# An inference step of a four-layer hybrid trunk: last block in another order, weight chunks spread over a layer, the samples' convolution state loaded early

## The chip, the cores and the metric

The kernel runs as one program on the 8 NeuronCores of a Trainium2 chip. Each core handles one prompt sequence of 2048 rows and 16 of the 128 sample sequences (8 rows each, so 128 rows); the cores exchange nothing and each reads all the weights. The metric is the time on the device, in microseconds, of the slowest core.

## The reference

Layers 0 and 2 are even, 1 and 3 odd. Prompt rows start with empty histories, sample rows with a given state.

```python
def short_conv_mixer(zb, zc, zh, zg, hist, conv_w):
    y, new_hist = causal_depthwise_conv(zc * zh, hist, conv_w)          # 3 taps
    return zb * y * jax.nn.silu(zg), new_hist

def chunk_sgu_mixer(u, v, zg, ln_g, ln_b, w_s, b_s):
    vn = layer_norm(v, ln_g, ln_b)
    ...
    mixed = jnp.einsum("gij,bnjgc->bnigc", wm, vr) + ...                # 128-row chunks
    return u * mixed.reshape(bsz, t, W_C) * jax.nn.silu(zg), vn

def conformer_conv_mixer(za, zb, zg, hist, dw_w, dw_b, ln_g, ln_b):
    glu = za * jax.nn.sigmoid(zb)
    y, new_hist = causal_depthwise_conv(glu, hist, dw_w)                # 31 taps
    y = layer_norm(y + dw_b.astype(y.dtype), ln_g, ln_b)
    return jax.nn.silu(y) * jax.nn.silu(zg), new_hist

def odd_layer(x, hist_d, pre_g, post_g, w_in, w_out, ...):
    h = rms_norm(x, pre_g)
    u, v, gc, za, zb, gd = jnp.split(jnp.einsum("btd,de->bte", h, w_in), 6, axis=-1)
    yc, vn = chunk_sgu_mixer(u, v, gc, ...)
    yd, new_d = conformer_conv_mixer(za, zb, gd, hist_d, ...)
    o = jnp.einsum("bte,ed->btd", jnp.concatenate([yc, yd], axis=-1), w_out)
    return x + rms_norm(o, post_g), new_d, vn
```

An even layer has the same frame, with the short convolution and a pooling over windows of 2, 4, 8 and 16 rows (`c`, `h`, `b`, `ga` and `p`, `gb` in the code). d_model is 1024, each of the six parts 512 wide.

## The kernel before, in words

**Steps.** A layer is nine steps, called blocks here: blocks 0 to 3 and 5 to 8 are 256 prompt rows each, block 4 is the 128 sample rows. `all_steps` lists the 36 of them; `st.prev` and `st.nx` are the neighbours, `st.begins` is block 0, `st.ends` block 8, `st.nx is None` the very last (layer 3, block 8). Features lie on partitions, rows on the free axis. x goes through HBM between layers (`y_p`, `y_s`); six tiles `XT` of 128 rows hold it on the way.

**Engines.** Each engine has a program of its own, written by hand in the order in which it runs, with semaphores between them (`S.name.at(...)` is waited for, `.up(...)` is signalled). `unit_table` hands out three PSUM units of 4 KB per partition in turn, in the order of PE's work (`PESEQ`): a product waits until the one three before it has been read (`unit_free`).

PE runs the input projections (`inproj`, 32 matmuls each; `v_rows` for v), the output projection of the block before (`outproj(st.prev, ti)`, 16 matmuls for each 128 rows), the transposes of the next block's normalised rows (`h_turn`, into HT), the 31-tap convolution (`conv`, 128 small matmuls on WP4), the sums of the layer norm (`ln_mean`, `ln_var`, and `ln_bcast`, which spreads the inverse deviation RST over the partitions) and the mixing inside chunks (`mix`).

The conv module of a block is finished inside the next block: `ln_bcast` on PE, `ln_scale` on DVE, `ln_silu` on ScalarE (ACT), `y_d` on DVE, then the output projection. The last block has no next one, so before the change these stand alone behind its mixing, followed by both output projections.

**The exchange.** For the convolution the gated rows (in `XEB`, 30 rows of history ahead of them) are copied by four SP DMAs into shifted groups in `BIG` (`rv`, line 1146). In a sample block it overlaps the region of the previous block's `y_d`, so SP waits for `S.yd` there. The history of the samples comes from `st_d`: SP loads it as f32 into `BIG[:, 0:1920]` when the previous block's convolution is done (line 1159), and ScalarE's first instruction of the sample block copies it into `XEB` (line 611), ahead of the tanh of zb (line 621).

**Weights.** `RING` has 12 slots of 8 x 512 bf16. The 32 chunks (eight for each layer: six of w_in, two of w_out) are loaded by `load_chunk` on GpSimd's queue (POOL), converted from f32 on the way; chunk n waits until slot n - 12 is no longer used. Before: chunks 8 to 11 in blocks 1 and 2 of layer 0; then in block 8 of a layer the four chunks of the next layer's second half and two more, and another two in the block after. No chunk is left for layer 3 to load.

POOL also computes the powers for all norms: `pre` and `post(st.prev, ti)` for the RMS norms, `v_scale`, `ln_pow`. ScalarE's squares feed them (`pre_square`, `post_square`), DVE applies them (`h_rows`, `post_rows`).

## Time and profile before

| | us |
|---|---|
| median of 3 runs | 1272.09 (1210.25 to 1381.07) |
| the profiled execution | 1221.6 |
| its slowest core (6), first to last instruction | 1220.6 |
| the other cores | 1199.9 to 1220.2 |
| PE busy (matmul) | 1111.8 |
| DVE, ScalarE, POOL busy | 707.1, 475.7, 175.0 |

Times in a timeline count from the span's start. A windows line gives, for a stretch: its length, then busy us and number of instructions of PE, PE's weight loads, DVE, ScalarE and POOL, then the mean granted TensorE clock as a share of the full 2.4 GHz, the mean busy share of the DMA engines and the GB/s they moved. A timeline row gives start, duration, engine, line, operation, tiles and count, and in brackets the idle time ahead of it with what ended it. Ends of matmuls are modelled, and a few matmul records are missing (31 for 32).

### The profile page before, as it was taken

Reading aid. Unit: us, or ns where it says so; the run is one execution under the profiler, and the core shown is the slowest. Engines: PE = TensorE matmul, PEld = TensorE weight load, DVE = VectorE, ACT = ScalarE, POOL = GpSimd, SP = SyncE. Lnnn points to the kernel's source line nnn. Section 1 sums busy time; section 2 is a strip of 40 time slices with the busy share of each in tenths; the row PEclk is TensorE's granted clock in tenths of the full one; section 3 lists DMA queues with packets and bytes.
Section 4 is the critical chain, followed back from the end, with each engine's and each line's share of the span. In section 5 each row is a group of like instructions: output and inputs, shape, how many; then the busy total and the mean of one; then the engine's idle time right before and its main releaser. Section 6 shows DMA issues by size and latency. Waiting matters only on the chain.

```text
span 1220.6 us, 28053 instructions; the slowest of 8 cores (1199.9 to 1220.6 us)
## 1 busy us (share of the span) xinstructions
PE 1111.8 (91%) x10996; PEld 857.8 (70%) x11032; DVE 707.1 (58%) x1041; ACT 475.7 (39%) x761; POOL 175.0 (14%) x334
## 2 busy tenths in 40 slices
PE   3599989999899987999889999999989998799994
PEld 2477777777667765777667777777767776577772
DVE  3377876765445453555466677677635555455544
ACT  2233343343334442445443434333334434245432
POOL 2022110112111110111211213011211111011110
PEclk9799999999899997999999999999989999899997
DMA  9968841228992555234799233212693444724221
GB/s 162 177 148 145 181 141 35 70 89 129 212 222 71 123 141 147 77 109 122 126 178 169 75 96 119 91 64 86 100 208 85 107 133 110 179 75 109 75 70 41
DMA packets 71298, 146.41 MB, mean 120 GB/s; under 512 B 7264, under 2 KB 40928, under 8 KB 71136
## 3 DMA queue, kind: packets, MB, share of 16 engines
q1 hardware_dynamic: 37600, 110.80, 31.5%
q0 software_dynamic: 33568, 33.82, 21.1%
q8 instruction: 89, 1.46, 0.5%
q14 instruction: 41, 0.34, 0.1%
HBM read 115.57 MB, written 40.50 MB: 128 GB/s over the span
## 4 chain that ended last, share of the span: by engine, by line
PE 72%; DMA 11%; DVE 5%; ACT 4%; issue 4%; POOL 2%; SPq 1%; ACTq 0%; DVEq 0%; POOLq 0%
PE U L311 46%; PE U L341 13%; PE U L396 5%; DMA BIG<-XEB 5%; DMA RING<-w_in 3%; PE U L321 3%; PE HT L355 2%; SPq L1146 1%; DMA y_p<-XT 1%; DVE U L704 1%; ACT HB L504 1%; DMA XT<-y_p 1%; ACT BIG L550 1%; DMA XT<-xp 1%; DVE XT L707 1%
## 5 line engine op out<-in xcount | busy, mean ns | idle before, releaser
L311 PE MATMUL U<-H,RING 128*128 128x256 bf16 (+1 forms) x6336 | 689.9, 270 | 17.1 <-DMA RING<-w_in 8.0
L311 PEld LDWEIGHTS U<-H,RING 128*128 128x128 bf16 x6336 | 594.5, 99 | 90.2 <-issue 20.5
L341 PE MATMUL U<-RING,YB 128*128 128x512 bf16 x1070 | 241.7, 384 | 10.8 <-DVE YB L732 10.0
L341 PEld LDWEIGHTS U<-RING,YB 128*128 128x128 bf16 x1088 | 107.3, 99 | 139.6 <-issue 18.8
L704 DVE SCALAR_TENSOR_TENSOR U<-U,SM,GPOST 128x1024 f32<-128x1024 f32 x68 | 87.8, 1291 | 59.7 <-POOL SM L1009 59.2
L492 ACT ACTIVATE H<-HT 128x1024 bf16<-128x1024 bf16 x68 | 69.7, 1026 | 90.4 <-PE HT L355 90.4
L694 DVE SCALAR_TENSOR_TENSOR HB<-XT,SM,GPRE 128x1024 bf16<-128x1024 f32 x68 | 84.5, 1282 | 28.3 <-POOL SM L998 28.3
L521 ACT ACTIVATE T<-U 128x1024 bf16<-128x1024 f32 x68 | 69.5, 1021 | 70.5 <-PE U L341 67.6
L995 POOL TENSOR_SCALAR SM<-SM 128x2 f32<-128x2 f32 (+1 forms) x36 | 8.8, 243 | 609.5 <-ACT HB L504 609.5
L396 PE MATMUL U<-BIG,WP 128*32 128x256 bf16 (+1 forms) x2304 | 70.9, 287 | 23.4 <-DMA BIG<-XEB 21.0
L707 DVE TENSOR_TENSOR XT<-XT,U 128x1024 f32<-128x1024 f32 x68 | 83.1, 1222 | 7.1
L396 PEld LDWEIGHTS U<-BIG,WP 128*32 128x32 bf16 x2304 | 63.0, 105 | 32.1 <-issue 29.2
L504 ACT ACTIVATE HB<-XT 128x1024 bf16<-128x1024 f32 x68 | 71.0, 1045 | 27.4 <-DMA XT<-y_p 16.7
L355 PE MATMUL HT<-IDB,HB 128*128 128x128 bf16 x544 | 43.4, 224 | 37.1 <-DVE HB L694 30.8
L826 DVE SCALAR_TENSOR_TENSOR T<-BIG,PAR,T 128x256 f32<-128x256 f32 (+1 forms) x144 | 56.5, 465 | 28.9 <-ACT T L580 28.9
L355 PEld LDWEIGHTS HT<-IDB,HB 128*128 128x128 bf16 x544 | 35.2, 100 | 49.0 <-issue 45.6
L321 PE MATMUL U<-RING,H 128*128 128x512 bf16 x254 | 59.6, 387 | 7.9 <-DVE T L880 7.1
L874 DVE SCALAR_TENSOR_TENSOR XEB<-T,U 128x1024 bf16<-128x1024 f32 (+1 forms) x18 | 21.0, 1165 | 67.2 <-ACT T L621 67.2
L580 ACT ACTIVATE T<-BIG,PAR 128x256 f32<-128x256 f32 (+1 forms) x72 | 29.9, 485 | 74.6 <-DVE BIG L812 74.6
L621 ACT ACTIVATE T<-U 128x1024 f32<-128x1024 f32 (+1 forms) x18 | 17.5, 973 | 101.5 <-PE U L311 97.4
L321 PEld LDWEIGHTS U<-RING,H 128*128 128x128 bf16 x272 | 26.9, 99 | 36.0 <-issue 8.7
L663 ACT ACTIVATE BIG<-U,PAR 128x256 f32<-128x256 f32 (+1 forms) x72 | 27.3, 462 | 59.9 <-PE U L396 59.9
(88 smaller groups left out, 864.4 us busy)
## 6 DMA issues: line engine op xcount, KB each, us to landing
y_p<-XT SPq DMA_DIRECT2D x64, 512.0 KB, 3.6
RING<-w_in POOLq DMA_DIRECT2D x24, 1024.0 KB, 26.5
XT<-y_p SPq DMA_DIRECT2D x48, 512.0 KB, 5.0
BIG<-XEB SPq DMA_DIRECT2D x64, 287.0 KB, 5.2
XT<-xp SPq DMA_DIRECT2D x16, 512.0 KB, 5.4
RING<-w_out POOLq DMA_DIRECT2D x8, 1024.0 KB, 40.0
BIG<-XEB SPq DMA_DIRECT2D x8, 608.0 KB, 10.8
GPRE<-norm_pre SPq DMA_DIRECT2D x4, 512.0 KB, 7.4
```

Of the source, the lines that this page charges most:

```text
L311: ins = pe.matmul(u4(st, name)[:, g, :], lhsT=RING[:, slot(st, c), k, g * 128:(g + 1) * 128], rhs=H[:, st.si % 2, k, 0:st.n], start=(k == ...
L321: ins = pe.matmul(un(st, "v")[:, ti * 512:(ti + 1) * 512], lhsT=H[:, st.si % 2, k, ti * 128:(ti + 1) * 128], rhs=RING[:, slot(st, 3), k, : ...
L341: ins = pe.matmul(un(st, name)[:, hf * 512:(hf + 1) * 512], lhsT=YB[:, k, ti * 128:(ti + 1) * 128], rhs=RING[:, slot(st, 6 + hf), k, :], s ...
L355: ins = pe.transpose(out=HT[:, k, :], in_=HB[:, ti, k * 128:(k + 1) * 128], identity=IDB[:, :])
L396: ins = pe.matmul(u4(st, "conv")[32 * j:32 * j + 32, J, :], lhsT=WP4[:, m_, q, :], rhs=rhs, start=(m_ == 0), stop=(m_ == 7), tile_position ...
L492: return a.activation(out=out, in_=in_, func=AF.Copy)
L504: a.activation(out=HB[:, ti, :], in_=XT[:, q % NX, :], func=AF.Square, scale=1.0 / 32.0, accum_out=MSP[:, ti:ti + 1]).then_inc(*S.msp.up(( ...
L521: a.activation(out=YSQ[:, :], in_=un(st, "out%d" % ti), func=AF.Square, scale=1.0 / 32.0, accum_out=MSO[:, ti:ti + 1]).then_inc(*S.mso.up( ...
L694: v.scalar_tensor_tensor(out=HB[:, ti, :], in0=XT[:, q % NX, :], scalar=RSP[:, ti:ti + 1], in1=GPRE[:, :], op0=ALU.mult, op1=ALU.mult).the ...
L704: v.scalar_tensor_tensor(out=o, in0=o, scalar=RSO[:, ti:ti + 1], in1=GPOST[:, :], op0=ALU.mult, op1=ALU.mult).then_inc(*S.og.up((st.si, ti)))
L707: v.tensor_tensor(out=x, in0=x, in1=o, op=ALU.add).then_inc(*S.xn.up((st.si, ti)))
L826: v.scalar_tensor_tensor(out=Y3[:, g], in0=SX[:, g, :, k:k + T], scalar=CAW[:, i, k, g:g + 1], in1=Y3[:, g], op0=ALU.mult, op1=ALU.add).th ...
```

## The change

1. The last block has an order of its own on PE, ScalarE, DVE and POOL: the conv module's work comes as early as it can, the output projections of the block before are put behind it, and scale, silu and product are done in halves of 128 rows (`ln_scale_half`, `ln_silu_half`, `y_d_half`). Its y goes into the idle half of `H` (`y_in`), since `YB` is still being read.
2. `load_chunk`: block 8 loads four chunks, blocks 2, 5, 6 and 7 one each, for the next layer.
3. The samples' conv state is loaded in block 1, by POOL, as bf16, into a region that nothing else uses in blocks 1 to 3 (`STD`); ScalarE copies it at the end of block 3 (`sample_history`).
4. In odd sample blocks one `h_turn` stands before `conv`, and its copy to `H` before the bias.
5. In the first block of layer 2, DVE does `ln_scale(st.prev)` before the pooling.

```diff
 PESEQ = {"even": ("p", "c", "h", "ga", "O0", "O1", "b", "gb", "mix"),
          "odd": ("za", "zb", "gc", "v", "O0", "O1", "conv", "u", "gd", "mix"),
+         "odd last": ("za", "zb", "gc", "v", "u", "conv", "gd", "mix", "O0", "O1"),
...
     for st in steps:
-        for name in PESEQ["even" if st.par == 0 else "odd" if st.kind == "p" else "odd samples"]:
+        for name in PESEQ["even" if st.par == 0 else "odd samples" if st.kind == "s" else "odd" if st.nx is not None else "odd last"]:
...
+    STD = BIG[:, 2304:3264].bitcast(BF16)
...
+    def y_in(st):
+
+        return YB if st.nx is not None else H[:, (st.si + 1) % 2, :, :]
...
+                    if st.nx is not None:
+                        pe.wait_ge(*S.yd.at(st.si))
+            if st.nx is None:
+                pe.wait_ge(*S.yd.at((st.si, ti)))
             name = "out%d" % ti
             unit_free(st, name)
             for hf in range(2):
                 if st.begins:
                     pe.wait_ge(*RINGS[slot(st, 6 + hf)].at(st.chunk0 + 6 + hf))
                 for k in range(8):
-                    ins = pe.matmul(un(st, name)[:, hf * 512:(hf + 1) * 512], lhsT=YB[:, k, ti * 128:(ti + 1) * 128],
+                    ins = pe.matmul(un(st, name)[:, hf * 512:(hf + 1) * 512], lhsT=y_in(st)[:, k, ti * 128:(ti + 1) * 128],
                                     rhs=RING[:, slot(st, 6 + hf), k, :], start=(k == 0), stop=(k == 7))
-            ins.then_inc(*S.pp.up((st.si, name)))
+                if hf == 1:
+                    ins.then_inc(*S.pp.up((st.si, name)))
+                else:
+                    ln_bcast(halfway)
...
+            v_rows(st)
+            if st.nx is None:
+                inproj(st, 4)
+                conv(st)
+                inproj(st, 5)
+                ln_mean(st)
+                spatial(st)
+                outproj(st.prev, 0)
+                ln_var(st)
+                outproj(st.prev, 1, halfway=st)
+            else:
+                outproj(st.prev, 0)
+                outproj(st.prev, 1)
+            if st.nx is None:
+                pass
+            elif st.kind == "p":
+                conv(st)
+                h_turn(st.nx, 0)
+                inproj(st, 4)
+                ln_mean(st)
+                h_turn(st.nx, 1)
+                inproj(st, 5)
+                ln_var(st)
+            else:
+                inproj(st, 4)
+                inproj(st, 5)
+                h_turn(st.nx, 0)
+                conv(st)
+                h_turn(st.nx, 1)
+            if st.nx is not None:
...
-        ln_bcast(steps[-1])
...
+        def ln_silu_half(st, ti):
+
+            YN = yn4(st)[:, :, ti * 128:(ti + 1) * 128]
+            a.wait_ge(*S.yn.at((st.si, ti)))
+            for g in range(4):
+                ins = a.activation(out=YN[:, g, :], in_=YN[:, g, :], func=AF.Silu, scale=CLG[:, st.i, g:g + 1],
+                                   bias=CLB[:, st.i, g:g + 1])
+            ins.then_inc(*S.yn1.up((st.si, ti)))
...
+        def sample_history(st):
+
+            a.wait_ge(*S.xe_in.at(st.si))
+            a.wait_ge(*S.rv.at(st.prev.si))
+            a.wait_ge(*S.gh.at(st.prev.si))
+            a.activation(out=xe_hist(st)[:, :, :, 0:30], in_=STD.rearrange("p (g s e) -> p g s e", g=4, s=16),
+                         func=AF.Copy, scale=2.0).then_inc(*S.xeh_a.up(st.si))
...
-            if st.kind == "s":
-                a.wait_ge(*S.xe_in.at(st.si))
-                a.wait_ge(*S.rv.at(st.prev.si))
-                a.wait_ge(*S.gh.at(st.prev.si))
-                a.activation(out=XE[:, :, :, 0:30], in_=BIG[:, 0:1920].rearrange("p (g s e) -> p g s e", g=4, s=16),
-                             func=AF.Copy, scale=2.0).then_inc(*S.xeh_a.up(st.si))
...
+            if st.nx is None:
+                bias_d(st)
                 gd_silu(st)
-            a.wait_ge(*S.pp.at((st.si, "conv")))
-            if st.prev.par == 1:
-                a.wait_ge(*S.yd.at(st.prev.si))
-            elif st.l == 1:
-                a.wait_ge(*S.bias.at("all"))
-            for g in range(4):
-                ins = a.activation(out=YN[:, g, :], in_=u4(st, "conv")[:, g, :], func=AF.Identity, bias=CDB[:, i, g:g + 1])
-            ins.then_inc(*S.yn0.up(st.si))
-            h_evac(st.nx, 0)
-            h_evac(st.nx, 1)
-            if st.kind == "p":
                 ln_square(st)
-                gd_silu(st)
                 ln_dev(st)
+                post_square(st.prev, 0)
+                for ti in range(2):
+                    ln_silu_half(st, ti)
+                post_square(st.prev, 1)
+            else:
+                post_square(st.prev, 0)
+                post_square(st.prev, 1)
+                if st.kind == "s":
+                    gd_silu(st)
+                    h_evac(st.nx, 0)
+                bias_d(st)
+                if st.kind == "p":
+                    h_evac(st.nx, 0)
+                h_evac(st.nx, 1)
+                if st.kind == "p":
+                    ln_square(st)
+                    gd_silu(st)
+                    ln_dev(st)
+                if st.nx.kind == "s":
+                    sample_history(st.nx)
...
+        def ln_scale_half(st, ti):
+
+            half = slice(ti * 128, (ti + 1) * 128)
+            YN = yn4(st)[:, :, half]
+            v.wait_ge(*S.lnb.at(st.si))
+            v.wait_ge(*S.ysq.at(st.si))
+            v.tensor_tensor(out=YN, in0=YN, in1=ML[:, half].unsqueeze(1).broadcast_to([128, 4, 128]), op=ALU.mult).then_inc(
+                *S.yn.up((st.si, ti)))
+
+        def y_d_half(st, ti):
+            half = slice(ti * 128, (ti + 1) * 128)
+            v.wait_ge(*S.yn1.at((st.si, ti)))
+            v.wait_ge(*S.sgd.at(st.si))
+            y_free(st)
+            v.tensor_tensor(out=y_in(st)[:, 4:8, half], in0=yn4(st)[:, :, half], in1=sgd4(st)[:, :, half], op=ALU.mult).then_inc(
+                *S.yd.up((st.si, ti)))
...
+            ln_scale(st.prev)
...
@@ -896,16 +976,20 @@
             v.wait_ge(*S.mv.at((st.si, st.nt - 1)))
             v.scalar_tensor_tensor(out=NMR[:, 0:st.nt], in0=MV[:, 0:st.nt, 0], scalar=-1.0, in1=RS[:, 0:st.nt], op0=ALU.mult,
                                    op1=ALU.mult).then_inc(*S.nmr.up(st.si))
-            h_rows(st.nx)
-            post_rows(st.prev, 0)
-            post_rows(st.prev, 1)
-            if st.kind == "s":
+            if st.nx is None:
                 gate(st)
-            v.wait_ge(*S.yn0.at(st.si))
-            v.tensor_copy(out=g4(st, YBF), in_=yn4(st)).then_inc(*S.ybf.up(st.si))
-            if st.kind == "p":
+                bf_copy(st)
                 ln_center(st)
-                gate(st)
+            else:
+                h_rows(st.nx)
+                post_rows(st.prev, 0)
+                post_rows(st.prev, 1)
+                if st.kind == "s":
+                    gate(st)
+                bf_copy(st)
+                if st.kind == "p":
+                    ln_center(st)
+                    gate(st)
             v.wait_ge(*S.pp.at((st.si, "mix")))
             if st.begins:
...
@@ -922,7 +1006,13 @@
             v.wait_ge(*S.mt.at(st.si))
             v.wait_ge(*S.gm.at(st.si))
             y_free(st)
-            v.tensor_tensor(out=YB[:, 0:4, 0:st.n], in0=g4(st, T0), in1=G, op=ALU.mult).then_inc(*S.ym.up(st.si))
+            v.tensor_tensor(out=y_in(st)[:, 0:4, 0:st.n], in0=g4(st, T0), in1=G, op=ALU.mult).then_inc(*S.ym.up(st.si))
+            if st.nx is None:
+                for ti in range(2):
+                    ln_scale_half(st, ti)
+                for ti in range(2):
+                    y_d_half(st, ti)
+                    post_rows(st.prev, ti)
             if st.kind == "s":
...
@@ -1051,33 +1139,27 @@
         p.wait_ge(*S.setup.at("all"))
         pre(steps[0])
         for st in steps:
-            n0 = st.chunk0 + NSLOT
-            if st.begins and st.l:
-                n0 = st.chunk0 - 8 + NSLOT
             if st.par == 1 and st.prev.kind == "s":
                 ln_pow(st.prev)
             pre(st.nx)
             if st.ends:
                 for c in range(4):
-                    load_chunk(n0 + c)
+                    load_chunk(st.chunk0 + NSLOT + c)
             if st.par == 1:
                 v_scale(st)
             post(st.prev, 0)
+            if st.nx is None:
+                ln_pow(st)
             post(st.prev, 1)
-            if st.si in (1, 2):
-                load_chunk(6 + 2 * st.si)
-                load_chunk(7 + 2 * st.si)
-            if st.begins and st.l:
-                load_chunk(n0 + 6)
-                load_chunk(n0 + 7)
-            if st.ends:
-                load_chunk(n0 + 4)
-            if st.par == 1 and st.kind == "p":
+            if st.b in (2, 5, 6, 7):
+                load_chunk(st.chunk0 + 8 + (2, 5, 6, 7).index(st.b))
+            if st.par == 1 and st.kind == "p" and st.nx is not None:
                 ln_pow(st)
-            if st.ends:
-                load_chunk(n0 + 5)
             if st.si == 11:
                 pool_weights(1)
+            if st.par == 1 and st.b == 1:
+                p.wait_ge(*S.d.at(st.prev.prev.si))
+                p.dma_start(out=STD, in_=st_d[st.i]).then_inc(*S.xe_in.up(st.si + 3, 16))
             if st.par == 0 and 1 <= st.b <= 4:
                 taps(st.l + 1, 2 * st.b - 2)
                 taps(st.l + 1, 2 * st.b - 1)
...
-            if st.par == 1 and st.nx is not None and st.nx.kind == "s":
-                q.wait_ge(*S.pp.at((st.si, "conv")))
-                q.dma_start(out=BIG[:, 0:1920], in_=st_d[st.i]).then_inc(*S.xe_in.up(st.nx.si, 16))
```

PE in the last block, from the v rows on (L311 is `inproj`, L321 `v_rows`, L341 `outproj`, L396 `conv`, L406 `ln_mean`, L416 `ln_var`, L468 `mix`, L427 `ln_bcast`), before:

```order
L321 MATMUL U<-RING,H 128x512 x16
L341 MATMUL U<-RING,YB 128x512 x32
L396 MATMUL U<-BIG,WP 32x256 x128
L311 MATMUL U<-H,RING 128x256 x32
L406 MATMUL ML<-T,MEANB 128x256 x4
L311 MATMUL U<-H,RING 128x256 x32
L416 MATMUL ML<-MEANB,T 128x1 x8
L468 MATMUL U<-WMT,DVN 128x128 x8
L427 MATMUL ML<-IDENT,SM 128x128 x2
L341 MATMUL U<-RING,YB 128x512 x32
```

And after (`inproj` is now L317, `v_rows` L327, `outproj` L350, `conv` L408, `ln_mean` L418, `ln_var` L428, `mix` L452, `ln_bcast` L439):

```order
L327 MATMUL U<-RING,H 128x512 x16
L317 MATMUL U<-H,RING 128x256 x32
L408 MATMUL U<-BIG,WP 32x256 x128
L317 MATMUL U<-H,RING 128x256 x32
L418 MATMUL ML<-T,MEANB 128x256 x4
L452 MATMUL U<-WMT,DVN 128x128 x8
L350 MATMUL U<-RING,YB 128x512 x16
L428 MATMUL ML<-MEANB,T 128x1 x8
L350 MATMUL U<-RING,YB 128x512 x8
L439 MATMUL ML<-IDENT,SM 128x128 x2
L350 MATMUL U<-RING,YB 128x512 x8
L350 MATMUL U<-RING,H 128x512 x32
```

The 32 matmuls of `outproj` for the block before moved from ahead of the convolution to behind the mixing, and the broadcast now stands in the middle of their second half; u moved ahead of the convolution.

PE in sample block 4 of layer 1, from the output projections of the block before (`h_turn` is L355), before:

```order
L321 MATMUL U<-RING,H 128x512 x8
L341 MATMUL U<-RING,YB 128x512 x32
L311 MATMUL U<-H,RING 128x128 x64
L396 MATMUL U<-BIG,WP 32x128 x128
L355 MATMUL HT<-IDB,HB 128x128 x16
L468 MATMUL U<-WMTS,DVN 128x128 x4
L311 MATMUL U<-H,RING 128x256 x32
```

And after (`h_turn` L367):

```order
L350 MATMUL U<-RING,YB 128x512 x32
L317 MATMUL U<-H,RING 128x128 x64
L367 MATMUL HT<-IDB,HB 128x128 x8
L408 MATMUL U<-BIG,WP 32x128 x128
L367 MATMUL HT<-IDB,HB 128x128 x8
L452 MATMUL U<-WMTS,DVN 128x128 x4
L317 MATMUL U<-H,RING 128x256 x32
```

One of the two transposes of the next block's rows moved ahead of the convolution. On ScalarE the row of the state's copy keeps its place between the variance of block 3 and the tanh of block 4; what moved is the load that it waits for.

POOL from the end of layer 0 through block 0 of layer 1, before (L986 is a chunk, L995 and L998 `pre`, L1017 and L1020 `v_scale`, L1006 and L1009 `post`, L1026 and L1029 `ln_pow`):

```order
L986 DMA RING<-w_in 128x8x512 x2
L995 TENSOR_SCALAR SM<-SM 128x2
L998 TENSOR_TENSOR SM<-SM 128x2
L1017 TENSOR_SCALAR SM<-MV 128x2
L1020 TENSOR_TENSOR SM<-SM 128x2
L1006 TENSOR_SCALAR SM<-SM 128x1
L1009 TENSOR_TENSOR SM<-SM 128x1
L1006 TENSOR_SCALAR SM<-SM 128x1
L1009 TENSOR_TENSOR SM<-SM 128x1
L986 DMA RING<-w_in 128x8x512 x2
L1026 TENSOR_SCALAR SM<-SM 128x2
L1029 TENSOR_TENSOR SM<-SM 128x2
```

And after (`pre` L1083 and L1086, `v_scale` L1105 and L1108, `post` L1094 and L1097, `ln_pow` L1114 and L1117):

```order
L1083 TENSOR_SCALAR SM<-SM 128x2
L1086 TENSOR_TENSOR SM<-SM 128x2
L1105 TENSOR_SCALAR SM<-MV 128x2
L1108 TENSOR_TENSOR SM<-SM 128x2
L1094 TENSOR_SCALAR SM<-SM 128x1
L1097 TENSOR_TENSOR SM<-SM 128x1
L1094 TENSOR_SCALAR SM<-SM 128x1
L1097 TENSOR_TENSOR SM<-SM 128x1
L1114 TENSOR_SCALAR SM<-SM 128x2
L1117 TENSOR_TENSOR SM<-SM 128x2
```

The two chunks ahead of block 0 and the two within it are gone. The same ten rows follow for block 1, and behind them the load of the state.

## Rows read from the trace of the kernel before

**Rows 1.** the page of core 6: head, and chain that ended last.
```profile
span 1220.6 us, 28053 instructions; the slowest of 8 cores (1199.9 to 1220.6 us)
...
PE 72%; DMA 11%; DVE 5%; ACT 4%; issue 4%; POOL 2%; SPq 1%; ACTq 0%; DVEq 0%; POOLq 0%
```

**Rows 2.** the cores: span and mean granted TensorE clock.
```profile
core 5: 1209.7 us, clock 0.972
...
core 7: 1220.2 us, clock 0.967
```

**Rows 3.** windows of core 6, a block each.
```profile
93.15:122.34 29.19, 29.14 (x245) 23.21 (x244) 21.31 (x33) 12.04 (x19) 7.50 (x10) 1.00 0.80 146
290.43:333.21 42.78, 36.94 (x371) 27.72 (x371) 15.88 (x22) 13.75 (x21) 5.92 (x11) 0.92 1.09 209
333.21:370.21 37.00, 34.30 (x379) 26.12 (x377) 19.10 (x24) 15.24 (x26) 4.15 (x10) 1.00 0.93 213
370.21:404.19 33.98, 33.93 (x378) 25.93 (x377) 19.00 (x24) 15.28 (x26) 4.14 (x10) 1.00 0.35 94
615.84:650.48 34.64, 31.27 (x250) 23.97 (x249) 25.60 (x44) 13.68 (x24) 7.65 (x11) 0.95 1.00 151
650.48:684.50 34.02, 30.97 (x245) 23.95 (x244) 21.82 (x34) 12.16 (x19) 5.64 (x8) 0.95 0.76 166
880.07:920.50 40.43, 36.14 (x373) 27.35 (x373) 15.89 (x22) 13.81 (x21) 3.26 (x8) 0.92 0.99 220
1161.30:1220.56 59.26, 42.83 (x397) 29.16 (x396) 27.02 (x34) 16.52 (x30) 5.61 (x14) 0.86 0.19 57
```

**Rows 4.** the same on core 1, layer 3 block 0.
```profile
875.40:909.50 34.10, 33.71 (x375) 25.74 (x374) 15.74 (x22) 13.93 (x21) 3.26 (x8) 1.00 1.03 255
```

**Rows 5.** the exchange's line, last block.
```profile
L1146 SPq DMA_DIRECT2D BIG<-XEB x4: 564/1058/1863, 1171.6 to 1174.4; - x4
...
DMA to landing us min/median/max: 4.0/5.3/5.5
```

**Rows 6.** timeline of PE, last block: start us, duration us.
```profile
1175.68 7.07 PE L341 MATMUL U<-RING,YB 128*128 128x512 bf16 x32
1182.68 3.70 PE L396 MATMUL U<-BIG,WP 128*32 128x256 bf16 x128
...
1196.65 0.68 PE L427 MATMUL ML<-IDENT,SM 128*128 128x128 f32 x4 [2.10 <-POOL SM L1029]
1203.25 8.95 PE L341 MATMUL U<-RING,YB 128*128 128x512 bf16 x31 [5.92 <-DVE YB L732]
```

**Rows 7.** the exchange's line, layer 1 block 0.
```profile
L1146 SPq DMA_DIRECT2D BIG<-XEB x4: 604/666/691, 300.1 to 302.2; - x4
...
  PE U L396: 4.0, 1
...
DMA to landing us min/median/max: 9.8/11.0/12.9
```

**Rows 8.** timeline of DVE, layer 2 block 0.
```profile
628.47 1.22 DVE L723 TENSOR_TENSOR BIG<-BIG,ML 128x1024 f32<-128x1024 f32 x1
```

**Rows 9.** timeline of PE, layer 2 block 0.
```profile
619.78 10.64 PE L311 MATMUL U<-H,RING 128*128 128x256 bf16 x96
633.79 8.54 PE L341 MATMUL U<-RING,YB 128*128 128x512 bf16 x31 [3.37 <-DVE YB L732]
```

**Rows 10.** timeline of ScalarE, layer 1 block 4.
```profile
442.93 1.81 ACT L611 ACTIVATE XEB<-BIG 128x1920 bf16<-128x1920 f32 x1 [4.44 <-DMA BIG<-st_d]
```

**Rows 11.** timeline of PE, layer 1 block 4.
```profile
440.52 3.74 PE L311 MATMUL U<-H,RING 128*128 128x128 bf16 x64
447.21 2.92 PE L321 MATMUL U<-RING,H 128*128 128x512 bf16 x7 [2.95 <-DVE T L880]
...
466.73 3.60 PE L396 MATMUL U<-BIG,WP 128*32 128x128 bf16 x128 [5.49 <-DMA BIG<-XEB]
...
474.67 6.45 PE L311 MATMUL U<-H,RING 128*128 128x256 bf16 x32 [1.15 <-ACT H L492]
```

61 lines of the change are left out of this document (34 added, 27 removed).

## The prediction

> **What bounds the kernel now.** First the head of the page and the cores: the profiled execution took 1221.6 us, its slowest core spans 1220.6, and that span is TensorE (PE) work, which holds 72% of the chain that ended last [rows 1]. Cores 6 and 7 end last; core 5 ends 11 us earlier [rows 2]. So the time falls only where PE waits or runs at the lower clock. I therefore cut the span of core 6 into blocks with the windows view, each from the first input projection of one block to that of the next [rows 3]. The reader is to see that most blocks are flawless: an odd-layer block takes 33.98 us with PE busy 33.93 of them at full clock, an even one 29.19 with 29.14. Everything to be won lies in the blocks that are longer. Those this change touches are: layer 1 block 0 (42.78) and block 1 (37.00); layer 2 block 0 (34.64) and block 1 (34.02); the sample blocks of layers 1 and 3; and the last block with its tail (59.26). Layer 3 block 0 (40.43 on core 6, 34.10 on core 1 [rows 4]) is a yardstick, since before it only four weight chunks are loaded, not eight.
>
> **Weight chunks.** Before, chunks 12 to 19 and 20 to 27 are queued around the starts of layers 1 and 2; the windows there have a DMA share of 0.76 to 1.09. After, four stay at the boundary and the other four go one each into blocks 2, 5, 6, 7.
> What is hurt by the queue is the exchange BIG<-XEB that builds the shifted copies for the convolution, which SP issues. Undisturbed, as in the last block, its four DMAs start at 1171.6 to 1174.4 and land at most 5.5 us later, at 1179.9 [rows 5], while PE comes to the convolution at 1182.7, without a wait [rows 6]: 2.8 us of slack. In layer 1 block 0 the last of the four starts at 302.2 and needs 12.9 us, to 315.1, and the convolution waited 4.0 us [rows 7].
> Block 1 of layer 1 has no weights in flight after the change: 37.00 - 33.98 = 3.0 us saved. Block 0 still has its four: the exchange meets the same first chunks, so its 4 us wait stays. What may go is the disturbance behind it. The bounds are 0 and 42.78 - 34.10 = 8.7; on the same core layer 3 block 0, with four chunks, took 2.35 less than this one, so I take 1.5, near that row.
> Block 1 of layer 2 (34.02 against 29.19) lost time because the rows of x for a later block were stored and loaded behind weights (PE's wait there ends with a transpose whose row was late). Chunks 26 and 27, issued within block 0, are what is still in flight then, and they move: 4.8 us saved, on cores 6 and 7 that is (bounds 0 and 4.8).
> The moved chunks themselves I cost at nothing. They are issued behind the second post-norm scale of their block, some 23 us into it (where POOL has them in the boundary blocks too), and the next exchange begins 10 us into the following block (1171.6 after 1161.3). Layer 0 has two chunks issued together at the end of block 1 already, and block 2, into which they run (93.15 to 122.34, DMA share 0.80), took 29.19 us at full clock [rows 3]. Cover gone, the price is that of the first rival.
>
> **Layer 2 block 0.** DVE's scaling by the inverse deviation now comes ahead of the pooling work. Before, it ran at 628.47 [rows 8], although PE's broadcast stands ahead of the 96 matmuls that begin at 619.78, so was there by 620. Behind it come ScalarE's silu and the product, and PE's output projection began at 633.79 after 3.37 us of waiting and took 8.54 us [rows 9] for what takes 7.07 at full clock [rows 6]. After: scaling at 620 to 621.3, pooling 0.5 us later (done by 629, since the scaling at 628.47 stood behind it), silu meanwhile, product of 1.2 us to 630.3. PE comes at 619.78 + 10.64 = 630.4. So the wait and the slow clock go: 3.37 + 1.47 = 4.8 us. What is late next is the product itself, by less than 0.3 us.
>
> **Sample blocks (layers 1 and 3, block 4).** Before, ScalarE waited 4.44 us for the conv state, copied it for 1.81 us from 442.93 on, until 444.7, and only then did tanh [rows 10]. PE had given tanh its input zb by 442.4: it is the first of the two projections that take 3.74 us from 440.5 [rows 11]. After, the state lies there three blocks earlier and the copy runs at 438.5 to 440.3, in the 4.44 us in which ScalarE now idles; tanh starts at 442.5, 2.1 us sooner. Behind it hang both waits of PE: the 2.95 us before the v rows (zb x za must be formed to free the unit), of which some 0.8 stays, and the exchange, which SP issues only once the previous block's silu and product are done, both queued behind that tanh. So the convolution starts 2.1 us sooner, at 464.6. In layer 3 the same wait was 4.11 us, so 3.3 there.
> Second part: after the convolution PE did both transposes and ScalarE bias, copy, copy, so 7.94 us passed from 466.73 to 474.67. Now one transpose and one copy lie inside the wait for the exchange. Bias ends at start + 4.9, one copy of 1.0 follows: 6.0. That is 1.9 us saved each time. The projection at 474.67 took 6.45 us where 3.5 is full clock, so the lower clock stood over it; with fewer waits I give back 1.0 each, between 0 and those 2.9. Sum: 2.1 + 1.9 + 1.0 and 3.3 + 1.9 + 1.0 = 11.2 us. On a core where the state came in time only the last two terms remain: 5.8 for both.
> The load itself moves from SP to POOL, as it converts to bf16. It is issued behind the deviation's power of block 1, about 2 us into block 2, 8 us ahead of the next exchange; on SP's queue before, ScalarE's wait for it was all that showed. The 2.8 us of slack covers what reaches into the exchange: nothing.
>
> **Last block.** Before, PE had nothing between the mixing matmuls (end 1194.55) and the last output projection but the broadcast: waits of 2.10 and 5.92 us, then 8.95 us for 31 matmuls at the lower clock [rows 6]. After, the order on PE is: u, convolution, gd, mean, mixing, previous output projection 0, variance, previous projection 1 with the broadcast halfway, then the two last projections. From the end of the v rows (1175.68): u 3.5 (10.64 for three [rows 9]) to 1179.2; the exchange lands at 1179.9 [rows 5], a new wait of 0.8; convolution 3.65, gd 3.5, mean and mixing 0.9 to 1188.0; projection 0 3.5, variance 0.2, half of projection 1 1.75 to 1193.5. The broadcast needs ScalarE's copy, but POOL's power now stands behind post(prev, 0), which waits for ScalarE's square of projection 0: 1192.2 + 1.2 (square), + 0.9 + 1.0 on POOL: 1195.6, a new wait of 2.2. Broadcast 0.5, second half 1.75: 1197.9. Scale, silu and product of half the columns (0.7, 1.65 and 0.7 us with their hand-overs) end at 1200.2, a wait of 2.3. Two projections of 3.5: 1207.2, against 1212.2 before: 5.0 saved, and the tail behind it (square, power, two DVE rows, store: 8.35 us) stays. Three waits of that size may call the lower clock again: 1.7 us for a stretch like that of block 0 of layer 2. Taken: 3.5, between 0 and 5.0.
>
> **Sum.** 3.0 + 1.5 + 4.8 + 4.8 + 11.2 + 3.5 = 28.8. 1221.6 - 28.8 = 1192.8, so **1193 us**, 2.3% less. The other cores lose their own part of this, without the 4.8 of layer 2 block 1, from 1211 at most, so they end near 1188: core 6 or 7 still decides.
>
> **Rivals.**
> (1) *The moved chunks become the new wait*, the case that ends slower. Each of 12 blocks would hold its successor up as the boundaries do: 4.8 us in even layers (eight times) and 6.4 in layer 1 (40.43 - 33.98, four times), 64 us: 1257. It overtakes the gain from six blocks on, and from ten or more it is slower by over 2%. For it: the exchange took 12.9 us beside weights and 5.5 without. Against: layer 0's block 2 lost nothing to two chunks, and a chunk issued 23 us into a block of 34 has 21 us before the next exchange. Chance 0.05.
> The Trainium skill ("DMA: Bandwidth & Descriptors", Queues, rings and completion order) states that each DMA engine takes turns between its queues packet by packet. By that alone an exchange beside one weight queue would take twice its 5.5 us, 11.0, and the convolution of layer 1 block 0 would have waited 2.1 us, not 4.0; the trace has 12.9, so the rule is somewhat short here. With it a block of layer 1 would lose 4.5 in place of 6.4, and this rival would come to 1249.
> (2) *The gain stops half way*: the samples' exchange is bound by its own issue and landing and the state waits were short, and the last block pays the low clock. Then samples give 5.8, the last block 0, layer 2 block 1 nothing if other traffic did it: 28.8 - 5.4 - 3.5 - 4.8 = 15.1: 1206. Chance 0.25.
> (3) *It doesn't do what it says*: neither state nor chunks were what was waited for, and only layer 2 block 0 is repaired: 1217. Chance 0.07.
> (4) *More goes than I count*: layer 1 block 0 falls to 34.1 as on core 1 in layer 3 (7.2 beyond my 1.5), and layer 3 block 0 too if cores drift apart: 1186 to 1180. Chance 0.13.
>
> **Chances and range.** My own case, 1187 to 1199, has 0.50, of which 0.10 lies above 1197.2. Two per cent is about what a measurement of this kernel can tell from no change. Faster by more: 0.40 + 0.13 = 0.53; within: 0.10 + 0.25 + 0.07 = 0.42; slower: 0.05. At the level of the profiled execution the range is 1178 to 1212. But the three runs shown spread from 1210 to 1381, with a median 50.5 us above that execution; the same saving from that median gives 1243, so the range reaches there.
>
> **What would show it.** Right: layer 1 block 1 near 34.0, layer 2 blocks 0 and 1 near 29.5, no ScalarE wait for the state, tanh right behind zb, about 6 us from a sample's convolution to the next block, and three PE waits of 1 to 2.5 us in the last block in place of 2.1 and 5.9. Wrong: waits of PE for BIG<-XEB in layer 1 blocks 3, 6, 7, 8, or even blocks 3, 6, 7, 8 above 29.2; or a convolution of the last block that waits far more than 1 us.

## The result, and the profile after

The changed kernel takes 1193.66 us, the median of four runs (1191.6 to 1212.57); the kernel before, run beside it, 1242.86 (1210.25 to 1381.07). The ratio is **0.985** [0.983, 0.987]: 18 us or 1.5% less, within 2%. In some runs the cores of one die ran at a lower clock than the others and the run took longer; the ratio leaves these out (of before it keeps 1210.25 and 1213.62), and the profiled execution of after is one of them (cores 0 and 1), so core 6 is read here, as before. The prediction's 1193 us was met, its 2.3% was not: it subtracted 28.8 us from an execution of 1221.6.

The page's head and chain (of core 0, against [rows 1]), then the cores (against [rows 2]):

```profile
span 1211.5 us, 28100 instructions; the slowest of 8 cores (1182.8 to 1211.5 us)
...
PE 78%; DMA 8%; DVE 4%; issue 3%; ACT 3%; POOL 2%; SPq 1%; ACTq 0%; DVEq 0%; POOLq 0%
```
```profile
core 0: 1211.5 us, clock 0.957
...
core 5: 1186.0 us, clock 0.979
core 6: 1186.1 us, clock 0.984
core 7: 1187.6 us, clock 0.984
```

Cores 6 and 7, 11 us behind core 5 before, now end with it. The windows of core 6, a block each, as in [rows 3] (window, us, busy us of PE, PEld, DVE, ACT, POOL, then clock, DMA share, GB/s): layer 0 block 2; layer 1 blocks 0, 1, 4 (samples) and 5; layer 2 blocks 0 and 1; layer 3 block 0; last block with tail.

```profile
92.14:121.34 29.20, 29.15 (x246) 23.19 (x245) 21.31 (x33) 11.94 (x19) 6.20 (x9) 1.00 0.29 63
289.26:329.24 39.98, 35.05 (x373) 26.55 (x372) 16.06 (x22) 13.92 (x21) 3.26 (x8) 0.96 1.01 222
329.24:363.23 33.99, 33.94 (x379) 25.94 (x377) 19.00 (x24) 15.24 (x26) 4.14 (x10) 1.00 0.41 105
...
430.76:463.92 33.16, 24.05 (x355) 18.36 (x354) 16.61 (x23) 15.17 (x27) 3.98 (x10) 0.90 0.62 149
463.92:495.05 31.13, 30.74 (x366) 24.44 (x367) 15.69 (x23) 13.76 (x24) 4.16 (x9) 1.00 0.52 105
602.00:633.23 31.23, 29.75 (x251) 23.48 (x249) 25.21 (x44) 13.69 (x24) 4.88 (x8) 1.00 0.50 105
633.23:662.42 29.19, 29.14 (x245) 23.20 (x244) 22.18 (x34) 11.92 (x19) 5.24 (x8) 1.00 0.32 103
857.81:896.86 39.05, 35.02 (x374) 26.73 (x373) 16.07 (x22) 13.82 (x21) 3.26 (x8) 0.96 1.04 223
...
1131.40:1186.11 54.71, 40.92 (x396) 28.59 (x396) 27.24 (x36) 17.74 (x34) 5.62 (x14) 0.97 0.21 62
```

Against [rows 3], 37.00 has become 33.99, 34.64 31.23, 34.02 29.19, 59.26 54.71: the blocks that the prediction named did fall. Layer 1 block 0 keeps most of its excess (39.98), and so does layer 3 block 0 (39.05). The exchange's line in layer 1 block 0 (against [rows 7]) and in the last block (against [rows 5]):

```profile
L1228 SPq DMA_DIRECT2D BIG<-XEB x4: 604/634/687, 299.1 to 301.1; - x4
...
  PE U L408: 2.9, 1
...
DMA to landing us min/median/max: 9.2/10.5/11.8
```
```profile
L1228 SPq DMA_DIRECT2D BIG<-XEB x4: 568/1045/1868, 1141.7 to 1144.5; - x4
...
  PE U L408: 0.9, 1
...
DMA to landing us min/median/max: 4.1/5.5/5.7
```

PE in the last block (against [rows 6]; in brackets its wait and who ended it): the predicted three waits of 0.8, 2.2 and 2.3 us are there, as 0.89, 2.31 and 2.06, and the two last projections run at full clock.

```profile
1150.33 3.70 PE L408 MATMUL U<-BIG,WP 128*32 128x256 bf16 x128 [0.89 <-DMA BIG<-XEB]
...
1166.20 0.68 PE L439 MATMUL ML<-IDENT,SM 128*128 128x128 f32 x4 [2.31 <-POOL SM L1117]
...
1170.68 7.07 PE L350 MATMUL U<-RING,H 128*128 128x512 bf16 x31 [2.06 <-DVE H L809]
```

PE in layer 2 block 0 (against [rows 9]): the projection has no wait and full clock, but the transpose behind it now waits for DVE's pre-norm product HB. HB comes 3.1 us sooner in the block than before (21.4 us into it, 24.5 before), but it still stands behind the product of layer 1's conv module and the short convolution on DVE.

```profile
616.86 6.85 PE L350 MATMUL U<-RING,YB 128*128 128x512 bf16 x31 [0.27 <-issue]
624.91 0.61 PE L367 MATMUL HT<-IDB,HB 128*128 128x128 bf16 x8 [1.21 <-DVE HB L751]
```

ACT, then PE, in layer 1's sample block (against [rows 10] and [rows 11]): the state is copied without a wait, and 6.07 us pass from the convolution's start at 457.85 to the next block at 463.92, where 7.94 did.

```profile
431.40 1.81 ACT L659 ACTIVATE XEB<-BIG 128x1920 bf16<-128x1920 bf16 x1
435.70 0.60 ACT L672 ACTIVATE T<-U 128x512 f32<-128x512 f32 x1 [2.49 <-PE U L317]
```
```profile
438.12 1.67 PE L327 MATMUL U<-RING,H 128*128 128x512 bf16 x7 [0.84 <-DVE T L960]
...
457.85 3.60 PE L408 MATMUL U<-BIG,WP 128*32 128x128 bf16 x128 [5.45 <-DMA BIG<-XEB]
...
463.92 3.65 PE L317 MATMUL U<-H,RING 128*128 128x256 bf16 x32 [1.14 <-ACT H L519]
```

### The profile page after: what moved, and what is told of

Same layout as the page of the kernel before. It is cut to its first block, busy times and chain, and to the rows that moved or that the text cites. A ratio compares the mean times of both kernels' runs of the same rounds, so it can differ in the third digit from the quotient of the medians.

```text
span 1211.5 us, 28100 instructions; the slowest of 8 cores (1182.8 to 1211.5 us)
## 1 busy us (share of the span) xinstructions
PE 1121.4 (93%) x10995; PEld 862.2 (71%) x11032; DVE 707.3 (58%) x1043; ACT 476.2 (39%) x765; POOL 175.4 (14%) x336
## 4 chain that ended last, share of the span: by engine, by line
PE 78%; DMA 8%; DVE 4%; issue 3%; ACT 3%; POOL 2%; SPq 1%; ACTq 0%; DVEq 0%; POOLq 0%
PE U L317 49%; PE U L350 14%; PE U L408 5%; PE U L327 4%; DMA BIG<-XEB 3%; DMA RING<-w_in 3%; PE HT L367 2%; ACT HB L531 1%; DMA XT<-xp 1%; DVE U L761 1%; SPq L1228 1%; PE ML L439 1%; PE U L391 1%; PE ML L418 1%; DVE XT L764 1%
## 5 line engine op out<-in xcount | busy, mean ns | idle before, releaser
L317 PE MATMUL U<-H,RING 128*128 128x256 bf16 (+1 forms) x6336 | 692.1, 270 | 18.4 <-DMA RING<-w_in 6.3
L317 PEld LDWEIGHTS U<-H,RING 128*128 128x128 bf16 x6336 | 595.2, 99 | 92.6 <-issue 22.1
L350 PE MATMUL U<-RING,YB 128*128 128x512 bf16 x1038 | 236.3, 386 | 1.9 <-DVE YB L793 0.5
L350 PEld LDWEIGHTS U<-RING,YB 128*128 128x128 bf16 x1056 | 104.2, 99 | 126.8 <-issue 19.7
L1083 POOL TENSOR_SCALAR SM<-SM 128x2 f32<-128x2 f32 (+1 forms) x36 | 8.6, 240 | 601.8 <-ACT HB L531 601.8
L408 PE MATMUL U<-BIG,WP 128*32 128x256 bf16 (+1 forms) x2304 | 74.0, 296 | 21.5 <-DMA BIG<-XEB 20.5
L408 PEld LDWEIGHTS U<-BIG,WP 128*32 128x32 bf16 x2304 | 64.7, 108 | 33.0 <-issue 28.8
L367 PE MATMUL HT<-IDB,HB 128*128 128x128 bf16 x544 | 43.9, 226 | 31.7 <-DVE HB L751 30.4
L367 PEld LDWEIGHTS HT<-IDB,HB 128*128 128x128 bf16 x544 | 35.8, 101 | 41.7 <-issue 38.2
L327 PE MATMUL U<-RING,H 128*128 128x512 bf16 x254 | 60.6, 393 | 2.7 <-DVE T L960 1.7
L327 PEld LDWEIGHTS U<-RING,H 128*128 128x128 bf16 x272 | 27.2, 100 | 31.8 <-issue 10.2
## 6 DMA issues: line engine op xcount, KB each, us to landing
RING<-w_in POOLq DMA_DIRECT2D x24, 1024.0 KB, 15.3
```

What stands on the lines that cost most here:

```text
L317: ins = pe.matmul(u4(st, name)[:, g, :], lhsT=RING[:, slot(st, c), k, g * 128:(g + 1) * 128], rhs=H[:, st.si % 2, k, 0:st.n], start=(k == ...
L327: ins = pe.matmul(un(st, "v")[:, ti * 512:(ti + 1) * 512], lhsT=H[:, st.si % 2, k, ti * 128:(ti + 1) * 128], rhs=RING[:, slot(st, 3), k, : ...
L350: ins = pe.matmul(un(st, name)[:, hf * 512:(hf + 1) * 512], lhsT=y_in(st)[:, k, ti * 128:(ti + 1) * 128], rhs=RING[:, slot(st, 6 + hf), k, ...
L367: ins = pe.transpose(out=HT[:, k, :], in_=HB[:, ti, k * 128:(k + 1) * 128], identity=IDB[:, :])
L408: ins = pe.matmul(u4(st, "conv")[32 * j:32 * j + 32, J, :], lhsT=WP4[:, m_, q, :], rhs=rhs, start=(m_ == 0), stop=(m_ == 7), tile_position ...
```

## Experiments

Ratios are to the kernel before, run on the same chip; "median" of a block is over the eight cores, cut as in the windows above. With one chip's ratio uncertain by 0.002 to 0.005, the blocks often tell more than the ratio.

**The kernel before again (g2).** No edit.

> The kernel before, unchanged, in a second execution. Theory A (the waits that the prediction's sum was made from belong to the kernel): layer 2 block 1 takes 34 us on the cores that end last, layer 3 block 0 40, and the execution ends near 1220. Theory B (they belong to that execution: the sum took the slowest core of one run as if all of its waits were always on the path): layer 2 block 1 takes 29.2 to 31 on most cores, layer 3 block 0 34 to 36, no core has both long, and the slowest core spans 1204 to 1214.

1208.9 us, cores from 1200.9 to 1207.8: theory B. Core 6 again, layer 1 block 1, layer 2 block 1 and layer 3 block 0:

```profile
332.13:369.49 37.36, 34.30 (x378) 26.11 (x377) 19.09 (x24) 15.24 (x26) 4.15 (x10) 1.00 0.94 208
...
645.41:674.61 29.20, 29.15 (x246) 23.22 (x245) 21.41 (x34) 11.94 (x19) 5.64 (x8) 1.00 0.83 181
870.00:904.98 34.98, 33.56 (x374) 25.62 (x373) 16.05 (x22) 13.83 (x21) 3.26 (x8) 1.00 1.01 242
```

The 34.02 and 40.43 of [rows 3] are gone from the same core of the same kernel. Block 1 of layer 2 was long on one core in eight here (33.2, core 2). This is one execution more; over all six executions profiled with the old chunk schedule (before, g2, e2, e3, e4, f3) 6 cores of 48 took over 33 us there, and none of 56 in the seven with the moved chunks and the boundary unchanged.

**Each part alone, on the kernel before.** e1 has only the chunk schedule:

```
-            if st.begins and st.l:
-                load_chunk(n0 + 6)
-                load_chunk(n0 + 7)
-            if st.ends:
-                load_chunk(n0 + 4)
+            if st.b in (2, 5, 6, 7):
+                load_chunk(st.chunk0 + 8 + (2, 5, 6, 7).index(st.b))
 ...
```

> The kernel before with the chunk schedule of after alone (four chunks in block 8, one each in blocks 2, 5, 6, 7). Theory A, the prediction's sum: 9.3 us less than before (layer 1 block 1 3.0, block 0 1.5, layer 2 block 1 4.8). Theory B, the sum was made on a core and an execution whose waits the undisturbed runs do not have: 3 to 5 us less, all of it in layer 1 block 1, since cores 0 to 5 showed no wait in layer 2 block 1. Theory C, the moved chunks cost what the boundary ones did: slower by 10 us or more. In the trace layer 1 block 1 should take 34.0 us on every core.

0.9977 [0.9953, 1.0002], 2.8 us, near theory B. Medians: layer 1 block 1 38.1 to 34.0, block 0 40.5 to 40.1, layer 2 block 1 29.6 to 29.2, and layer 3 block 0 up, 35.1 to 36.9. e2 has only the last block's new order and half-width steps:

```
+         "odd last": ("za", "zb", "gc", "v", "u", "conv", "gd", "mix", "O0", "O1"),
```

> The kernel before with the last block's order alone. Theory A: 3.5 us less. Theory B: 4.6 us less, as core 6 showed in the trace of after (50.9 to 46.3), since this part doesn't hang on other cores or DMAs. If the time is the maximum over cores and another core is held elsewhere, the same gain shows, as every core has this block.

0.9975 [0.9948, 1.0003]; last block and tail 59.4 to 56.2, 3.2 us, near theory A. Theory B took core 6 of the changed kernel; here all eight cores had 3.4 or 6.8 us at the lower clock ahead of the last projections, and seven took 56.1 to 56.4, one 54.4. e3 has only the samples' part:

```
+                h_turn(st.nx, 0)
                 conv(st)
-                h_turn(st.nx, 0)
 ...
+                p.dma_start(out=STD, in_=st_d[st.i]).then_inc(*S.xe_in.up(st.si + 3, 16))
```

> The kernel before with the state's early bf16 load and the moved transposes alone. Theory A: 11.2 us less. Theory B: 7 to 9 us less: 1.9 and about 1 to 2 of the clock for each of the two blocks, and only 1 to 2 us of state wait on cores where the state came nearly in time. No wait of ScalarE for the state in the trace.

0.9878 [0.9826, 0.9931]; the four sample blocks together 139.5 to 130.4, so 9.1 us (0.0075): theory B by the blocks, while the interval of the ratio holds 9.1 us and theory A's 11.2 alike. e4 has only this:

```
+            ln_scale(st.prev)
             v.wait_ge(*S.px.at(st.si))
 ...
-            ln_scale(st.prev)
             y_d(st.prev)
```

> The kernel before with ln_scale(st.prev) ahead of the pooling in layer 2's first block alone. Theory A: 4.8 us less. Theory B: 3.3 us less, as the trace of after shows (34.6 to 31.2), because something else is late next in that block by 1.2 to 1.5 us. The other parts of the trace stay as before.

0.9971 [0.9949, 0.9994]; layer 2 block 0 34.6 to 31.3, 3.3 us, theory B.

**The state late again (e8)**, on the changed kernel: SP loads it behind the convolution of block 3, and ScalarE copies it at the sample block's head.

```
-                p.dma_start(out=STD, in_=st_d[st.i]).then_inc(*S.xe_in.up(st.si + 3, 16))
+                q.wait_ge(*S.pp.at((st.si, "conv")))
+                q.dma_start(out=BIG[:, 0:1920], in_=st_d[st.i]).then_inc(*S.xe_in.up(st.nx.si, 16))
```

> The changed kernel, but the samples' convolution state is loaded and copied as in the kernel before (float32, by SP, after the convolution of the block before, copied ahead of tanh). Theory A (the prediction's terms 2.1 + 3.3 us for the early state): blocks 4 of layers 1 and 3 together take 5.4 us longer than in the changed kernel on the median of the cores (33.2 + 33.5), ratio to before 0.9895. Theory B (that wait was long only on the core and in the execution that the prediction read; elsewhere it moves little): the two blocks take 1 to 3 us longer together, ratio 0.986 to 0.988, and the wait for the state differs from core to core by over 1.5 us.

0.9892 [0.9858, 0.9926]; the sample blocks take 2.7 us more, not 5.4. ACT waits as [rows 10] has it, PE's two waits in the block follow:

```profile
439.52 1.81 ACT L659 ACTIVATE XEB<-BIG 128x1920 bf16<-128x1920 f32 x1 [4.17 <-DMA BIG<-st_d]
```
```profile
443.43 1.89 PE L327 MATMUL U<-RING,H 128*128 128x512 bf16 x8 [2.31 <-DVE T L960]
...
463.53 3.31 PE L408 MATMUL U<-BIG,WP 128*32 128x128 bf16 x128 [5.61 <-DMA BIG<-XEB]
```

By the ratio alone theory A (0.9895) fits; the sample blocks, the only ones that the edit touches, say theory B. ScalarE's wait is there on every core (5.9 to 10.2 us for the two blocks together in the kernel before), but of very different length (2.7 to 6.6 us in layer 1 here), and PE's wait ahead of the v rows is 1.5 to 1.9 us shorter each time. On core 6 it grows by 1.47 us (2.31 for 0.84), the convolution's by 0.16, and the block by 1.55. That is what 4.17 us of ScalarE are worth.

**The transposes back behind the convolution (f4)**, on the changed kernel:

```
-                h_turn(st.nx, 0)
                 conv(st)
+                h_turn(st.nx, 0)
                 h_turn(st.nx, 1)
```

> The changed kernel with both transposes of the sample blocks of layers 1 and 3 behind the convolution, as before; the state stays early. Theory A (the prediction's terms, 1.9 us for the copy behind the bias and 1.0 for the clock, in each of two blocks): blocks 4 and 5 of the two layers take 5.8 us longer together than in the changed kernel, ratio to before 0.9895 to 0.990. Theory B (the first transpose's copy is short and something else, the bias or the second copy, sets the next projection): 2 us or less together, ratio below 0.987.

0.9894 [0.9871, 0.9917]; sample blocks 129.9 to 135.7, 5.8 us, theory A. The time holds more than the edit: f1 (below), which ran on the same chip, had 0.9807, 11 us less. Of these some 6 stand in block 0 of layers 1 and 3 (41.3 and 41.1 here, 38.3 and 38.4 in f1), which the edit doesn't touch; why is not shown. The second transpose waits again for the first one's copy:

```profile
465.82 0.61 PE L367 MATMUL HT<-IDB,HB 128*128 128x128 bf16 x8 [1.81 <-ACT H L519]
...
467.80 4.42 PE L317 MATMUL U<-H,RING 128*128 128x256 bf16 x20 [1.15 <-ACT H L519]
```

**The old chunk schedule back (f3)**, on the changed kernel, e1's edit reversed.

> The changed kernel with the chunk schedule of the kernel before; the other three parts stay. Theory A (the prediction's terms 3.0 + 1.5 + 4.8 for the chunks): 9 us slower than the changed kernel, ratio to before 0.9925. Theory B (the chunk part is worth what its blocks give on undisturbed cores: layer 1 block 1 3 to 4 us, layer 2 block 1 0 to 1, minus 2 to 3 us that layer 3 block 0 pays for it): 1 to 3 us slower than the changed kernel, ratio 0.986 to 0.9875; layer 1 block 1 36 to 39, layer 3 block 0 35.0 to 35.5 on the median.

0.9867 [0.9839, 0.9894]. Medians: layer 1 block 1 34.0 to 38.1, layer 2 block 1 29.2 to 29.4, layer 3 block 0 down from 37.9 to 36.1. So by the blocks, theory B: the chunks' 9.3 us of the sum are about 3. By time they may be more. f1, with the moved chunks and on the same chip, ran in 1191.1 to 1196.6 us, f3 in 1196.1 to 1205.7: 7.6 us between the medians of the slowest core, 3.7 between the means of all cores. A median over the cores leaves out what the spread between them adds to the slowest. On core 6:

```profile
332.33:370.62 38.29, 35.85 (x380) 27.01 (x377) 19.09 (x24) 15.24 (x26) 4.17 (x10) 0.96 0.92 208
...
639.87:669.07 29.20, 29.20 (x247) 23.20 (x245) 21.82 (x34) 11.94 (x19) 5.65 (x8) 1.00 0.87 186
```

**A moved chunk into the exchange (e5)**: in layer 1 it is issued as soon as zb is projected.

```
+            if st.b in (2, 5, 6, 7) and st.l == 1:
+                p.wait_ge(*S.pp.at((st.si, "zb")))
+                load_chunk(st.chunk0 + 8 + (2, 5, 6, 7).index(st.b))
             pre(st.nx)
 ...
-            if st.b in (2, 5, 6, 7):
+            if st.b in (2, 5, 6, 7) and st.l != 1:
```

> The changed kernel, but in layer 1 the four moved chunks are issued as soon as PE has projected zb, so that each is in flight while the exchange of its own block is. Theory A (rival 1 of the prediction: a chunk beside the exchange costs what the boundary costs, the moved chunks are free only for their place 23 us into the block): the exchange, which lands 8 to 9 us after its first issue in blocks 2, 5, 6, 7 of the changed kernel, lands 14 to 16 us after it, the convolution, which stands 11.1 us behind that issue in program order (8.4 in block 5), waits 3 to 6 us, and the four blocks take 38 to 40 us in place of 34 (31 in block 5): 16 to 26 us more than the changed kernel, 1210 to 1218. Theory B (one chunk alone is harmless; the boundary is slow because four stand in line and because it also delays the scale of the v rows): landing at most 11, no wait in blocks 2, 6, 7, at most 3 us in block 5, and the time stays within 4 us of the changed kernel's 1192.

0.9912 [0.9879, 0.9946], 1198.6 us: between the two. Medians against the changed kernel's: block 2 34.0 to 35.5, block 5 31.4 to 37.2, blocks 6 and 7 34.0 to 34.2, 7.7 us in all. The exchange in block 5, against at most 5.5 us without the chunk:

```profile
L1231 SPq DMA_DIRECT2D BIG<-XEB x4: 552/610/1593, 476.7 to 479.6; - x4
...
  PE U L408: 3.5, 1
...
DMA to landing us min/median/max: 5.6/8.5/9.0
```

In block 6 of this core it took 8.7 and PE did not wait: there the convolution stands 11 us behind the first issue in program order, in block 5 only 8.4. Over all cores and the four blocks it took 8.5 to 10.6, against 5.0 to 6.6 in the changed kernel; PE waited on every core in blocks 2 (0.8 to 2.3 us) and 5 (2.7 to 5.2), and on some in blocks 6 and 7 (at most 1.7). So rival 1's price is real but smaller, and most of it is paid where the slack is short. The Trainium skill ("DMA: Bandwidth & Descriptors", Queues, rings and completion order) states that each DMA engine takes turns between its queues packet by packet; an estimate from that rule and the 5.5 us is 11.0 beside one weight queue. The 9.0 measured here lies 2 us below it, the 11.8 and 12.9 at the boundary lie above it. The boundary is no clean comparison, though: there the load of x rows was in flight beside the exchange too (issued at 295.0 and 298.0, landed at 304.6 and 306.8, with the exchange issued from 299.1 on, in the changed kernel).

**The moved chunks in other blocks (f1)**, on the changed kernel:

```
-            if st.b in (2, 5, 6, 7):
+            if st.b in (2, 3, 5, 6):
```

> The changed kernel, but the four moved chunks are issued in blocks 2, 3, 5, 6 in place of 2, 5, 6, 7. In the five kernels so far that have the moved chunks, layer 3 block 0 took a median of 36.8 to 38.7 us, in the four without them 35.0 to 35.5, though the same four chunks are issued ahead of it at the same place. Theory A (the chunk of block 7 makes it late: something of it is still behind the boundary's first chunk): layer 3 block 0 falls to 35.5 or less on the median, layer 1 block 0 by 1 us or so too, ratio to before 0.982 to 0.984. Theory B (block 7's chunk has landed and does not matter; the cores merely stand otherwise to each other): layer 3 block 0 stays at 36.8 to 38.7 and the ratio at 0.984 to 0.987.

0.9807 [0.9780, 0.9834], which would fit neither theory, but layer 3 block 0 stays at 38.4. The other blocks are within 0.7 us of the changed kernel's, but for layer 1's first and last (38.3 for 40.0, 39.4 for 38.1). So theory B: the ratio differs with the chip (the kernel before took 1217 us on it, 1212 beside the changed kernel), the 1193 us of this kernel do not. Ratios of runs on unlike chips can therefore be compared only roughly.

**The boundary (e6, f2, g1).** e6 issues the two output-projection chunks of the next layer in its block 0, behind the post-norm scales.

```
-                for c in range(4):
+                for c in range(2):
                     load_chunk(st.chunk0 + NSLOT + c)
 ...
+            if st.begins and st.l:
+                for c in range(2, 4):
+                    load_chunk(st.chunk0 - 8 + NSLOT + c)
```

> The changed kernel, but of the four chunks at a layer's end only the two that block 0 projects with are issued in block 8; the two of the output projection follow in block 0 of the next layer behind its second post-norm scale. Theory A (what is left of the boundary's cost is the queue in front of block 0's exchange and POOL's waits in front of the scale of the v rows): layer 1 block 0 falls from a median of 40 us to 34 to 35, layer 3 block 0 from 37.3 to 34.3, layer 1 block 8 from 38.2 to 34 to 35: 11 to 13 us off the changed kernel, near 1180, a ratio to the kernel before of 0.974 to 0.978. Theory B (block 0 waits for something else that is late at a layer's start, or the late output chunks are missed in block 1): blocks 0 stay above 38, or block 1 rises by what block 0 gives; ratio 0.983 to 0.987, as the changed kernel has.

0.9899 [0.9867, 0.9931], theory B. The gain is there (layer 1 block 0 40.0 to 36.4, block 8 38.1 to 35.6, layer 3 block 0 37.9 to 35.1), and is given back with more: layer 1 block 1 37.8, layer 2 block 1 36.3, layer 3 block 1 35.4, as the chunk is missed:

```profile
658.92 7.57 PE L350 MATMUL U<-RING,YB 128*128 128x512 bf16 x24 [7.00 <-DMA RING<-w_out]
```

g1 issues two chunks of layers 1 and 3 some 10 to 13 us earlier, the third where all four were, the fourth late, and ahead of layer 2 two in block 8 and two in block 0; it has e7's edit too. The first of its lines:

```
+            if st.ends and st.par == 0:
+                for c in range(2):
+                    load_chunk(st.chunk0 + NSLOT + c)
             pre(st.nx)
```

> The changed kernel with the last block's power ahead of both post-norm scales and another placing of the boundary's four chunks. Ahead of layers 1 and 3 two are issued in block 8 as soon as their slots are free (10 us sooner than before), the third behind the pre-norm power, the fourth in block 0 behind the second post-norm scale; ahead of layer 2 two in block 8 and two in block 0, all behind the pre-norm power. Theory A (the exchange of block 0 is late because the first two chunks, issued 17 us into block 8, are still landing 6 and 18 us into block 0 and the rest behind them): with the first two landed by then, block 0 of layers 1 and 3 falls from 40.0 and 37.9 us to 36 or less each, layer 1 block 8 from 38.1 to 36, blocks 1 stay: 8 us less than the changed kernel, ratio to before 0.976 to 0.979. Theory B (any chunk in flight in block 0 holds the exchange or the rows of x up, whichever it is): blocks 0 stay at 38 or above and the ratio at 0.981 or above.

0.9860 [0.9841, 0.9878], theory B: blocks 0 at 40.9 and 41.4. On core 6 the exchange needs only 5.5 us from issue to landing, for 11.8, but it is issued 15.3 us into the block, for 9.8: ahead of it on SP's queue stands the load of the x rows, which waits for their store. It lands 23.5 us into the block, as late as the 23.7 of the changed kernel, and PE waits longer still, for the copy of the v rows, which stands on ACT behind the squares of the next x rows, and these were not there. ACT and PE in layer 1 block 0, then the store of the x rows and the exchange:

```profile
307.69 1.06 ACT L531 ACTIVATE HB<-XT 128x1024 bf16<-128x1024 f32 x1 [5.96 <-DMA XT<-y_p]
...
313.89 1.45 ACT L698 ACTIVATE DVN<-U,SM 128x512 bf16<-128x512 f32 x2 [2.93 <-DVE SM L977]
```
```profile
315.73 5.13 PE L408 MATMUL U<-BIG,WP 128*32 128x256 bf16 x128 [4.82 <-ACT DVN L698]
```
```profile
L1195 SPq DMA_DIRECT2D y_p<-XT x2: 349/350/350, 285.7 to 288.3; - x2
...
DMA to landing us min/median/max: 16.3/16.3/16.3
```
```profile
L1238 SPq DMA_DIRECT2D BIG<-XEB x4: 602/1114/1952, 305.2 to 308.2; - x4
...
DMA to landing us min/median/max: 4.9/5.3/5.5
```

f2 moves e6's two late chunks to right behind block 0's pre-norm power (ahead of layer 2, behind the scale of the v rows in block 8), with e7's edit:

```
+            if st.begins and st.par == 1:
+                for c in range(2, 4):
+                    load_chunk(st.chunk0 - 8 + NSLOT + c)
             if st.par == 1:
                 v_scale(st)
```

> The changed kernel with the last block's power ahead of both post-norm scales, and with the boundary's four chunks placed apart: ahead of layers 1 and 3 two in block 8 and two (the output projection's) in block 0, right behind the pre-norm power, so just after the exchange; ahead of layer 2 two before and two behind the scale of the v rows. Theory A (what the late output chunks of the earlier experiment cost in blocks 1 came from their being issued 23 us into block 0, and their gain in blocks 0 and 8 is real): layer 1 blocks 0 and 8 near 36 and 35.6, layer 3 block 0 near 35, blocks 1 at 34.0, 29.2, 34.0: 9 us less than the changed kernel, with the power's 1.5 us 10 to 11: ratio to before 0.975 to 0.978. Theory B (the two chunks disturb the exchange or the v rows wherever they are): block 0 or 1 keeps 3 us or more of its excess and the ratio stays at 0.981 or above.

0.9824 [0.9797, 0.9850], 1194.9 us; blocks 0 at 41.6 and 40.1, theory B. Here too PE's convolution waited for the copy of the v rows, on every core of layer 1 block 0 (2.2 to 7.2 us).

**The power first (e7)**, in the last block:

```
-            post(st.prev, 0)
             if st.nx is None:
                 ln_pow(st)
+            post(st.prev, 0)
```

> The changed kernel, but in the last block POOL's power for the layer norm stands ahead of both post-norm scales of the block before. Theory A (the prediction's step: the broadcast's wait, 2.3 us on core 6, exists because the power stands behind the first scale, which waits for ScalarE's square): the wait ahead of L439 in the last block falls below 0.6 us, of which 1.5 to 2.3 us reach the end: ratio to before lower than the changed kernel's by 0.001 to 0.002. Theory B (the power waits for the variance anyway, and the silu or the last projection's input is next in line): the wait shrinks but the one ahead of the last output projections grows by as much, and the end stays within 0.5 us.

0.9840 [0.9805, 0.9875]. On core 6 the broadcast's wait is gone, the projection's stays, and from the convolution to the last projections 18.13 us pass in place of 20.35:

```profile
1161.65 0.68 PE L439 MATMUL ML<-IDENT,SM 128*128 128x128 f32 x4
...
1166.13 7.07 PE L350 MATMUL U<-RING,H 128*128 128x512 bf16 x32 [2.07 <-DVE H L809]
```

That is theory A, 2.2 us, on cores 0, 4 and 6, whose last block takes 52.3 or 52.4 us. On the other five it takes 53.9 to 54.2, with 3.4 us at the lower clock ahead of the last projections; core 3 against core 6, last block with tail:

```profile
1133.38:1187.28 53.90, 42.77 (x399) 29.05 (x396) 27.24 (x36) 17.75 (x34) 5.60 (x14) 0.91 0.21 63
```
```profile
1129.21:1181.57 52.36, 41.08 (x399) 28.60 (x396) 27.24 (x36) 17.79 (x34) 5.62 (x14) 0.97 0.22 65
```

The timing can't tell it from the changed kernel (0.985). No version here is shown to beat that by time.

## Why the prediction was wrong

**The step that failed is the sum's base**: "1221.6 - 28.8 = 1192.8" and "core 6 or 7 still decides". Core 6's waits were taken as the kernel's. The second execution ended at 1208.9, with 29.20 and 34.98 where [rows 3] has 34.02 and 40.43. On core 6 of the two profiled executions 34.5 us did go (1220.6 to 1186.1), more than the 28.8, and every term but layer 2 block 0's came there at its size or above: 3.0, 2.8, 4.8, 3.4, 13.0 and 4.5 us, in the order of the sum, for 3.0, 1.5, 4.8, 4.8, 11.2 and 3.5, with 1.4 in layer 3 block 0. But the runs of before that the ratio compares lay near 1212, and 18 went from them. The 1193 was met by luck: the base was some 10 us too high and the saving as much too large. The other cores were put near 1188 from 1211 at most, which they did (1183 to 1188): that sentence held the better forecast, 1.9%.

Term by term, predicted against the block medians of the runs:

| term | predicted | measured |
|---|---|---|
| layer 1 block 1 | 3.0 | 2.3 to 4.1 (36.3 and 38.1 in two executions of before, 34.0 on all cores after) |
| layer 1 block 0 | 1.5 | 0 to 0.5 (f3, e1; 2.8 on core 6) |
| layer 2 block 1 | 4.8 | 0 to 0.4 (g2, f3) |
| moved chunks | 0 | 0 in their own blocks, but layer 3 block 0 +1.8 to +2.8 |
| layer 2 block 0 | 4.8 | 3.3 (e4) |
| samples, early state | 5.4 | 2.7 (e8), 3.8 (f4 against before) |
| samples, copy and clock | 5.8 | 5.8 (f4) |
| last block | 3.5 | 4.6 (59.2 to 54.6), 3.2 alone (e2) |

With 3.2, 0.3, 0.2, -2.3, 3.3, 2.7, 5.8 and 4.6 the sum is 17.8, for 18 measured; with the ends of the ranges it is 14.5 to 20.7, so the agreement is in part chance. Rival 2, which gave nothing for layer 2 block 1, the state and the last block and came to 15.1 us, was nearer to the 18 than the sum was.

- *Layer 2 block 1* is the largest miss. The cause was as told, since without the chunks it is gone from every core, but the wait hit 2 cores in 8, then 1 in 8.
- *Early state*: the mechanism was right, and on core 6 the size too: PE's waits ahead of the v rows, 2.95 and 4.11 us, both became 0.84, which are the 2.1 and the 3.3. They were core 6's, again: the median core had 2.6 and 2.3 us before. The 4.11, in layer 3 before:

```profile
1032.48 2.29 PE L321 MATMUL U<-RING,H 128*128 128x512 bf16 x7 [4.11 <-DVE T L880]
```

- *Layer 2 block 0*: mechanism right; "What is late next is the product itself, by less than 0.3 us" missed the next in line, 1.2 us for the pre-norm product, whose place on DVE, behind the conv module's product and the short convolution, the edit left as it was.
- *Last block*: the waits came within 0.3 us (the broadcast's sum, 1192.2 + 1.2 + 0.9 + 1.0, is 1195.3 and not 1195.6), but the 1.7 us given to the lower clock were not due on core 6. Cores 2, 3 and 5 had 3.4 us at the lower level, and only core 5's block was longer for it (56.1 for 54.5 and 54.6); in e2 seven cores of eight paid about as much.
- *Layer 1 block 0*: the four chunks in front of its exchange stay, and so does its excess. e6 shows what is behind it (3.6 us) and g1 that the exchange is not alone: the x rows' store and load pass the same queue, ahead of it.
- *Rival 1* was rightly small; e5 puts its price at 7.7 us for the four blocks of layer 1 even with the chunk in flight beside the exchange, not 26.

**Open**: layer 3 block 0 has a median of 36.8 to 41.1 in the seven kernels with moved chunks and the boundary unchanged (after, e1, e5, e7, e8, f1, f4), and 35.0 to 36.1 in the six without (before, g2, e2, e3, e4, f3). The chunks there are issued at the same 17.4 us into block 8. In the changed kernel they land 2 to 4 us later than before (medians), but in f1 the first three land no later than before and the fourth 1.3 us later, and its block took 38.4. So neither block 7's chunk nor the chunks' landing alone explains it. On every core the block's length goes with the landing of its exchange: where that comes 22 us or less into the block, the block takes 35.1 us at most, where it comes 25 or more into it, at least 39.2. What makes the exchange late more often with the moved chunks was not found.

## What to carry to other kernels

Take the base and each wait from several cores, and better several executions: a wait that two cores of eight show is not yet a term of a sum whose result is a maximum over all. A wait of a helper engine is worth only what PE's next wait grows by (here ScalarE's less 1.5 to 1.9 us), so follow it to PE before it is counted. Before a transfer is moved, list every transfer that shares its queues' time with it (exchange, x rows) and the slack of each; e6 shortened the boundary's blocks and missed its chunk in the next, g1 freed the queue for the exchange and held up the x rows.

## What the runs showed of the hardware

- A weight chunk of 1 MB as bf16 in flight beside the four exchange DMAs made the last of them land 8.5 to 10.6 us after issue in place of 5.0 to 6.6 (e5 against the changed kernel, all cores; 9.0 for 5.5 in block 5 of core 6).
- The two 512 KB stores of x rows landed 2.7 to 3.0 us after issue with no chunk in flight (changed kernel, layer 3, core 6), 10.1 and 10.6 with four of the core's chunks in flight (layer 1's boundary) and 16.3 with two (g1). So the number of its own chunks doesn't settle it; what does was not found.
- The cores of one execution differ in the blocks with weights in flight: in the kernel before, layer 3 block 0, with a boundary's chunks in flight, spread over 34.0 to 40.4 us between cores, blocks 1 to 3, 6 and 7 of layer 3, without any, over less than 0.1.
